# Expert products of a mixture-of-experts encoder: order of the matmuls between two PSUM banks

### What is the reference?

```python
def expert_choice_ffn(h, router, w_gate, w_up, w_down):   # 16 experts a layer
    aff = jax.nn.softmax((xt @ router).astype(jnp.float32), axis=-1)
    gate, idx = lax.top_k(aff.T, cap)     # cap: 64 prompt rows and 32 sample rows an expert
    xe = xt[idx]
    hid = jax.nn.silu(jnp.einsum('ecd,edf->ecf', xe, w_gate)) * jnp.einsum('ecd,edf->ecf', xe, w_up)
    ye = jnp.einsum('ecf,efd->ecd', hid, w_down) * gate[..., None].astype(h.dtype)
    out = jnp.zeros_like(xt).at[idx.reshape(-1)].add(ye.reshape(-1, D))
```

### Which lines change?

In each slab of weights the loop over the two column halves moves from inside the passes to the outside of the chunks. Before, each (chunk, pass) gave one matmul to bank 0 and one to bank 1, so that two matmuls in a row had the same stationary operand and the bank changed with every matmul. After, the six matmuls of one half (2 chunks x 3 passes) follow each other to one bank, then the six of the other half; the stationary operand changes with every matmul. Number, shapes and operands of the matmuls, the order of the sums within a bank, the wait before a slab and the signal after it are the same.

```diff
                 for i in range(i0, i0 + NS):
                     pe.wait_ge(self.w_lo, after(self.number(run, e, i)))
                     hi, lo = self.hi(run, i), self.lo(run, i)
-                    for j in range(SL):
-                        c = (i - i0) * SL + j
-                        passes = [(a_hi, hi), (a_lo, hi), (a_hi, lo)]
-                        for n, (a, w) in enumerate(passes):
-                            for half in range(2):
+                    for half in range(2):
+                        for j in range(SL):
+                            c = (i - i0) * SL + j
+                            passes = [(a_hi, hi), (a_lo, hi), (a_hi, lo)]
+                            for n, (a, w) in enumerate(passes):
                                 last = pe.matmul(bank[:CAP, half], a[:, c], w[:, j, half * 512:(half + 1) * 512],
                                                  start=(c == 0 and n == 0), stop=(c == DC - 1 and n == 2))
                     last.then_inc(self.used, 1)
```

### Where does the old version spend its time?

How to read it: one execution, slowest core, us unless ns; L and a number is a source line. 1 busy time by engine, 2 the same in 40 slices (tenths; PEclk the granted TensorE clock), 3 DMA queues, 4 the chain that set the end, 5 groups by cost and what they waited for, 6 DMA issues and landing times. The chain is left out here.

```text
span 2351.9 us, 32970 instructions
## 1 busy us (share of the span) xinstructions
PE 2174.1 (92%) x11832; PEld 1660.4 (71%) x11832; DVE 1508.5 (64%) x2073; ACT 1292.7 (55%) x1629; POOL 293.9 (12%) x242
## 2 busy tenths in 40 slices
PE   4998998998969999999996999999969999999997
PEld 3787895666846777777765988887756777777774
DVE  4223124556378898898884345344477889889886
ACT  4234143446246777777675334344436777767774
POOL 1000023000001122112203010010000221221210
PEclk9998999999979999999996999999989999999998
DMA  3301104000179999999982011111149999999993
GB/s 133 88 30 48 57 8 161 23 12 1 70 289 396 395 384 386 389 390 382 388 303 104 32 50 43 41 31 72 45 180 399 386 391 391 382 389 388 384 389 139
DMA packets 139605, 503.90 MB, mean 214 GB/s; under 512 B 14935, under 2 KB 23511, under 8 KB 136196
## 3 DMA queue, kind: packets, MB, share of 16 engines
q1 hardware_dynamic: 132292, 477.39, 52.8%
q0 software_dynamic: 6944, 24.38, 4.5%
q10 hardware_dynamic: 288, 1.05, 0.1%
HBM read 472.77 MB, written 31.52 MB: 214 GB/s over the span
## 5 line engine op out<-in xcount | busy, mean ns | idle before, releaser
L2049 DVE TENSOR_TENSOR w_lo<-arena,w_hi_more 128x2048 fp32r<-128x2048 f32 x192 | 431.3, 2286 | 120.0 <-ACT w_hi_more L2045 120.0
L2049 DVE TENSOR_TENSOR w_lo<-arena,w_hi 128x2048 fp32r<-128x2048 f32 x192 | 433.0, 2284 | 22.6 <-ACT w_hi L2045 19.9
L2045 ACT ACTIVATE w_hi<-arena 128x2048 fp32r<-128x2048 f32 x192 | 355.8, 1904 | 22.0 <-PE proj_ps L2063 12.9
L2045 ACT ACTIVATE w_hi_more<-arena 128x2048 fp32r<-128x2048 f32 x192 | 356.4, 1903 | 3.7 <-DMA arena<-w_up 3.3
L749 ACT ACTIVATE arena<-proj_ps 128x512 f32<-128x512 f32 (+5 forms) x78 | 40.0, 513 | 244.9 <-PE proj_ps L735 230.8
L2063 PE MATMUL proj_ps<-w_lo,x_hi 128*96 128x512 f32 x512 | 161.3, 396 | 0.0
L2063 PE MATMUL pT_ps<-w_lo,h_hi 128*96 128x512 f32 x512 | 160.7, 395 | 0.0
L2063 PE MATMUL score_ps<-w_lo,x_hi 128*96 128x512 f32 x512 | 159.7, 393 | 0.0
L660 ACT ACTIVATE arena<-pT_ps 128x512 f32<-128x512 f32 (+3 forms) x140 | 74.8, 534 | 147.8 <-PE pT_ps L595 147.2
L751 DVE COPY arena<-proj_ps 128x256 f32<-128x256 f32 (+5 forms) x44 | 22.5, 511 | 176.9 <-PE proj_ps L735 174.6
L2063 PE MATMUL proj_ps<-w_hi_more,x_lo 128*96 128x512 f32 x368 | 114.9, 393 | 0.0
(11 more groups left out here) (249 smaller groups left out, 4887.3 us busy)
## 6 DMA issues: line engine op xcount, KB each, us to landing
arena<-w_gate SPq DMA_DIRECT2D x128, 1024.0 KB, 8.6
arena<-w_up SPq DMA_DIRECT2D x128, 1024.0 KB, 8.3
arena<-w_down SPq DMA_DIRECT2D x128, 1024.0 KB, 6.9
aT<-w_a SPq DMA_DIRECT2D x12, 1024.0 KB, 5.0
arena<-w_c SPq DMA_DIRECT2D x12, 1024.0 KB, 4.8
arena<-w_out SPq DMA_DIRECT2D x2, 4096.0 KB, 16.4
residual_rows<-x SPq DMA_DIRECT2D x12, 512.0 KB, 2.7
arena<-residual_rows SPq DMA_DIRECT2D x6, 1024.0 KB, 7.1
```

The source lines that it names most:

```text
L2045: act.activation(self.hi(run, i), self.raw[:, slot], ACT.Copy).then_inc(self.w_hi, 1)
L2049: dve.tensor_tensor(self.lo(run, i), self.raw[:, self.raw_slot(run, i)], self.hi(run, i).bitcast(F32), ALU.subtract).then_inc(self.w_lo, 1)
```

### How fast was the old version?

| what | value |
|---|---|
| time, median of 3 runs | 2355.86 us (2354.44 to 2357.35) |
| the profiled execution: its span, first to last instruction | 2351.9 us |
| mean granted TensorE clock over the span | 0.962 of full speed |
| PE busy | 2174.1 us, 92% of the span |
| PE weight loads (PEld, beside the matmuls) | 1660.4 us, 71% |
| DVE busy | 1508.5 us, 64% |
| ACT busy | 1292.7 us, 55% |
| moved by DMA | 503.90 MB, mean 214 GB/s; 382 to 399 GB/s in the slices that lie within the experts |
| chain that ended last, line 2063 (the expert matmuls) | PE `proj_ps` 8%, `pT_ps` 8%, `score_ps` 7% of the span |

### What was expected?

TensorE's matmul pace in the experts was taken as the bound: 4.4 ns x 4608 saves 20 us at most, about 17 us after slow stretches, and thin load margin may eat part; predicted 2341 us, range 2334 to 2358 us.

### Did it help?

New time over old: 1.0025, so close to no change.

| what | before | after |
|---|---|---|
| time, median of 10 runs each | 2355.69 us (2354.44 to 2357.35) | 2361.48 us (2357.45 to 2364.48) |
| ratio, 95% interval | | 1.0025 (1.0016 to 1.0033) |
| the profiled execution | span 2351.9 us | 2363.18 us, span 2360.9 us |
| a steady expert (start of gate to start of the next gate) | 34.573 us | 34.700 us |

The first lines of the page after: the number of instructions is that of before, and PE is busy 12.5 us longer.

The account below looks back on a forecast made before the run.

Parts of the forecast that it names:

- TensorE sets the pace in the experts: In the experts TensorE is busy for all of a 60 us stretch, and the load queue waits for slots its matmuls free.
- every nanosecond a matmul counts 4608 times: A change in the distance between two expert matmuls reaches the end of the kernel 4608 times.
- the nearest matmuls without a bank change were those of the output projection: Output projection: same 512 columns, three passes, new stationary operand each; its pace, 231 then 226.4 ns, was taken for the experts.
- The forecast's 226.4 ns: Output projection: fourteen matmuls in 3.17 us, taken as the pace a bank that stays would give the expert matmuls.
- the 4.4 ns that were put down to the bank: Expert matmuls: the saving claimed for each if the bank stays, from 230.8 ns to the projection's 226.4 ns.
- the 20 us: Expert matmuls: the most the change could save, 4.4 ns x 4608.
- about 17 us: Expert matmuls: the saving left when only 124 of 144 an expert run at the fast rate.
- The rival named as the strongest: Experts: first matmul after a bank change, or each new stationary operand, costs some 2 ns more; about 2365 us; slower: 0.07.
- the slower stretches of the projection: Output projection: soon after a break ten matmuls take 231 ns each; expected in experts after each transpose group, twice an expert.
- The loads as the next limit: Expert weight loads run at 388 GB/s, up to 399 seen, 2.8% more, against matmuls 1.9% faster; may eat part.

### Why was the prediction wrong?

The forecast was 2341 us, 15 us less than before; the kernel took 5.8 us more. The main cause is where the chunks of the stationary operand start. They lie 384 bytes a partition apart, so that every second chunk starts 128 bytes off a multiple of 256 from the tile's start, and with chunks that lie so the new order is the slower one: the step of an expert, from the start of its gate product to that of the next, went from 34.573 to 34.700 us. With the chunks 512 bytes apart, both orders took the same 34.453 us. 0.127 us x 32 experts is 4.1 us of the 5.8 us by which the kernel became slower, and most of the rest goes with a lower clock.

How a misplaced chunk costs time is shown only in part. The new order passes between well-placed and misplaced chunks four times in a slab of weights, the old order twice; their steps lie 0.247 and 0.120 us above 34.453 us, about 5 ns a passage in both, an estimate from these steps and the 12 slabs of an expert. But a run with four passages a slab, in which the stationary operand stood in pairs and 8 of the 12 matmuls of a slab used the well-placed chunk, came to 34.533 us, 1.7 ns a passage. So one price for every passage does not explain all runs, and the mechanism stays open.

- **That TensorE sets the pace in the experts and that every nanosecond a matmul counts 4608 times: right.** The load queue waited for TensorE before and after (in the same 240 us, for the slots that the down products free, 66.1 us before and 66.4 us after), and a pace that rose from 230.8 to 231.8 ns came out as 4.1 us.

- **That the nearest matmuls without a bank change were those of the output projection, and that the change added nothing that was not in them: the step that failed.** They had two more things that the experts have not, 128 stationary columns in place of 96, and chunks that lie well. The forecast's 226.4 ns is theirs and not that of a bank that stays. With 128 columns, twelve expert matmuls whose chunks both started at a multiple of 256 bytes took 2.72 us, 226.7 ns each, with the bank changing at every matmul and with six in a row to one bank alike. With 96 columns and every chunk at a multiple of 512 bytes the pace was 230.0 ns in both orders. By these runs the 4.4 ns that were put down to the bank are 0.8 ns of place (230.8 to 230.0 ns) and some 3.3 ns of width (230.0 to 226.7 ns). So the bank change, which was to be saved, had no price: with chunks that lie well, taking it away moved the step by nothing. And in a run with six matmuls in a row to one bank, but 8 of the 12 of a slab on a well-placed chunk in place of 6, the step was 34.533 us, under that of the old order.

- **That the 20 us were at most to be had, and about 17 us likely: wrong in kind and not in size.** The term was 4608 x 4.4 ns; what took its place is 4608 x 0.9 ns the other way, from another cause.

- **The rival named as the strongest, a cost of the first matmul after a bank change or of each new stationary operand: right in its sign, wrong in its mechanism.** With the old order and another stationary operand at every matmul the step stayed at 34.573 us. In that run the two operands that alternated lay 3072 bytes apart, twelve times 256, so that the places did not change, which fits. With the chunks 512 bytes apart the new order has its bank changes within a slab and its new operands as before, and its step is that of the old order. With the new order and only its passes exchanged, so that the operand repeats but the places follow each other as before, the step was 34.69 to 34.70 us, close to that of the new order.

- **That the slower stretches of the projection come after a break and pass, so that 124 of an expert's 144 matmuls would run at the fast rate: read rightly from its rows, but not to be carried over.** With one wait for a product in place of four, the second half of a product, 24 matmuls after the first 24, still ran at 232.1 ns (new order) and 230.8 ns (old order). What makes the first ten of the projection slow was not tried.

- **The loads as the next limit: not reached.** They ran at 391 GB/s after and 388 GB/s before in the same stretch.

What is left open is the remainder of the loss. In the profiled execution after, the clock fell to its lower level once at the start of the second expert of both layers, 1.7 us each time, behind the same 1.46 us of idle time that did not bring it down before. Over the timed runs the mean granted clock was 0.9598 against 0.9608 to 0.9614, worth about 1 to 1.5 us. The fall does not need the new order: it stands behind the same 1.46 us of idle time in traces of the old order too, in one layer of the run with another stationary operand at every matmul (second expert 36.15 us) and in both layers of the run with chunks 512 bytes apart (36.05 and 36.04 us). What decides in an execution whether the clock falls was not tried.

The Trainium skill, "TensorE: Matmul & The Clock Gate", section "Back-to-back issue gap", says that in a stream the distance of matmuls is set by the weight load and the matmul together. The traces agree: with the same moving operands the distance went from 230.0 to 231.8 ns by the place and the order of the loads alone. The same section's figures for 512 columns, about 131 ns sustained and 512/2.4 + 2.5 = 215.8 ns isolated, are below everything measured here for these float32r matmuls at the full clock, 226.7 to 232 ns; the measurement decides.

The Trainium skill, "SBUF — State Buffer", section "Operand start alignment", asks of a float32 operand only that it start at a multiple of 4 bytes, and says that this is about legality and not speed. Every start here fulfils it, and the pace still differed by the place: 34.453 us an expert at multiples of 512 bytes against 34.573 and 34.700 us at multiples of 384.

### What carries over to other kernels?

Before a pace is carried from one stream of matmuls to another, compare the width of the stationary operand and the place at which each chunk of it starts, not only shapes, types and banks; here these two explained what had been read as the price of a bank change. Lay chunks of a stationary operand at multiples of 512 bytes a partition where room allows: it took 0.12 us of 34.57 us off an expert and made the order of the matmuls indifferent (the time of the whole kernel, 2353.90 us beside 2355.24 us in the old order, shows it only at the edge of its interval). For differences of a nanosecond a matmul, compare the step of a loop in one trace, which repeated to 0.002 us in both orders, and not whole runs, which spread by several microseconds with the clock.

### What did the runs show of the hardware that was not expected?

- A wider stationary operand gave a faster stream: 128 columns at good places ran at 226.7 ns a matmul, 96 columns at good places at 230.0 ns, though the load of 128 columns is recorded as longer (188 ns in the projection against 161 ns in the experts).
- A chunk that starts 128 bytes off a multiple of 256 slows its matmuls: with 128 columns in the old order, 1.39 to 1.40 us for six against 1.37 us for the six of a chunk at a multiple of 256.
- The distances within a slab are not noise: they repeat to 2 ns (old order) and 1 ns (new order) in every steady expert of both layers, while DVE, ACT and the loads work beside them. So an average of them tells of the order and the places; what else happened to run did not show in it.
